# A decoder block with a mixture of experts: the router stage rebuilt by token block, and the base rows given buffers of their own

## The edit

The last output group goes by token block: all 24 products of block 0, then those of block 1, and so on; it waits for the second weight unit before it starts. Transposes of normed blocks and logits of block 0 stand between its blocks, and each block is ranked by itself. The prefix sum takes 4 products in place of 10, and the sum for the busiest expert comes after it. The table covers 128 rows, comes out of the product with rows on partitions (`row_hot` is now the operand whose columns become partitions), and its token part stands ahead of the gate part. Tables for rows past 128 are made in the branch that needs them. The first weight unit is split ahead of the gate table. The base rows have four buffers, and their four stores are issued without waiting for one another. The helper `norm_tile` (ScalarE) holds the former body of the norm loop.

```diff
-        merge_group(9)
-        mem["transpose"] = transpose
+
+        def last_group(t):
+            _, _, c, us = MERGE[9]
+            if t == 0:
+                te.wait_ge(branch_out, 16)
+                te.wait_ge(w_lo_made, us[1] + 1)
+            for i, u in enumerate(us):
+                for kk in range(4):
+                    a = (mT_hi[:, 4 * i + kk, t * P:(t + 1) * P], mT_lo[:, 4 * i + kk, t * P:(t + 1) * P])
+                    m = mm3(bank[:, 4 + t, :], a, wt(u, kk, 0, 512), i == 0 and kk == 0, i == 1 and kk == 3)
+                if i == 1 or t == 0:
+                    m.then_inc(proj_step, 1)
+
+        last_group(0)
+        last_group(1)
+        mem["turn_tile"](te, 0)
+        last_group(2)
+        mem["turn_tile"](te, 1)
+        mem["logits_tile"](te, 0)
+        last_group(3)
 
...
-                    if c == 1 and t > 0:
-                        mem["norm_x2"](ve, t - 1)
+                    if c == 1:
+                        mem["norm_x2"](ve, t)
+                        if t == 2:
+                            mem["route_tile"](ve, 0)
...
-    h2T = sb("h2T", [P, DC, S], 156)
+    h2T = [sb(f"h2T{i}", [P, DC, P], at) for i, at in enumerate((192, 136))]
...
-    row_hot = sb("row_hot", [P, NT * TOPK, S], 68, F32R)
-    entries = sb("entries", [P, NT * TOPK, 3, NE], 102, F32R)
-    table = sb("table", [3 * NE, S], 140)
+    iota_row_i = sb("iota_row_i", [P, P], 19.5, I32)
+    iota_row = sb("iota_row", [P, P], 19)
+    token_parts = sb("token_parts", [P, NT * TOPK, NE], 140, F32R)
...
+    base_rows_of = ybuf + [sb(f"base_rows{i}", [P, D], 156 + 4 * i) for i in range(2)]
...
-        pl.wait_ge(table_out, 1)
+        pl.wait_ge(chosen_made, NT)
         pl.memset(xg[0][:], 0.0).then_inc(xg_cleared, 1)
         pl.memset(xg[1][:], 0.0).then_inc(xg_cleared, 1)
         pl.wait_ge(xg_cleared, 2)
-        pl.wait_ge(tableT_out, 2)
         pl.wait_ge(h2_stored, 16 * NT)
         pl.wait_ge(b_parts_made, 2)
+        pl.wait_ge(table_out, 1)
         token_col(0, 0)
         early(0, 0)
         token_col(1, 1)
+        early(1, 1)
+        pl.wait_ge(table_out, 2)
         late(0, 0)
-        early(1, 1)
...
-            if t >= 1:
-                pl.wait_ge(base_stored[(t - 1) % 2], 16 * ((t + 1) // 2))
-            pl.indirect_dma_start(out_rows, bass.IndirectOffsetOnAxis(row_index[:, t:t + 1], 0), ybuf[t % 2][:], None,
-                                  bounds_check=S - 1, oob_is_err=False, compute_op=ALU.add).then_inc(base_stored[t % 2], 16)
-        pl.wait_ge(base_stored[1], 32)
+            pl.indirect_dma_start(out_rows, bass.IndirectOffsetOnAxis(row_index[:, t:t + 1], 0), base_rows_of[t][:], None,
+                                  bounds_check=S - 1, oob_is_err=False, compute_op=ALU.add).then_inc(base_stored[t], 16)
+        for t in range(NT):
+            pl.wait_ge(base_stored[t], 16)
...
+        mem["turn_tile"](te, 2)
+        mem["logits_tile"](te, 1)
+        mem["turn_tile"](te, 3)
+        mem["logits_tile"](te, 2)
+        mem["logits_tile"](te, 3)
 
         te.wait_ge(moe_consts, 9)
-        te.wait_ge(chosen_made, 1)
-        for t in range(NT):
-            for u in range(t + 1):
-                m = te.matmul(bank[:, 5, t * NE:(t + 1) * NE], (ones if u < t else tri)[:], chosen[:, u, :],
-                              start=u == 0, stop=u == t)
+        te.wait_ge(h2T_out, 6)
+        te.wait_ge(chosen_made, NT)
+        flat = chosen[:].rearrange("p t e -> p (t e)")
+        te.matmul(bank[:, 0, 0:NT * NE], tri[:], flat, start=True, stop=False)
+        for u in range(1, NT):
+            m = te.matmul(bank[:, 0, u * NE:NT * NE], ones[:], flat[:, 0:(NT - u) * NE], start=False, stop=u == NT - 1)
+        m.then_inc(place_made, 1)
         for u in range(NT):
-            m = te.matmul(bank[:, 5, NT * NE:(NT + 1) * NE], ones[:], chosen[:, u, :], start=u == 0, stop=u == NT - 1)
+            m = te.matmul(bank[:, 1, 0:NE], ones[:], chosen[:, u, :], start=u == 0, stop=u == NT - 1)
         m.then_inc(place_made, 1)
 
-        te.wait_ge(gate_rows_made, 1)
-        for t in range(NT):
-            m = transpose(bank[:, 7, t * P:(t + 1) * P], gate_rows[:, t].rearrange("p a c e -> p (a c e)"))
-        m.then_inc(gate_cols_made, 1)
-
-        te.wait_ge(entries_made, 3)
+        def table_of(dst, parts, j):
+            return te.matmul(dst, row_hot[:, j, :], parts, start=j == 0, stop=j == NT * TOPK - 1)
+
+        def token_table(j):
+            return table_of(bank[:, 4, 0:NE], token_parts[:, j, :], j)
+
+        def gate_table(j):
+            return table_of(bank[:, 5, 0:2 * NE], gate_parts[:, j].rearrange("p c e -> p (c e)"), j)
+
+        te.wait_ge(tokens_made, 1)
         for j in range(NT * TOPK):
             te.wait_ge(row_hot_made, j + 1)
-            m = te.matmul(bank[0:3 * NE, 6, :], entries[:, j].rearrange("p c e -> p (c e)"), row_hot[:, j, :],
-                          start=j == 0, stop=j == NT * TOPK - 1)
+            m = token_table(j)
         m.then_inc(table_made, 1)
-        te.wait_ge(table_out, 1)
-        for b in range(SLOTS):
-            m = te.matmul(bank[:, 4, b * 3 * NE:(b + 1) * 3 * NE], table[:, b * P:(b + 1) * P], ident[0:3 * NE, 0:3 * NE],
-                          is_transpose=True, start=True, stop=True)
-        m.then_inc(tableT_made, 1)
+        te.wait_ge(gates_made, 2)
+        for j in range(NT * TOPK):
+            m = gate_table(j)
+        m.then_inc(table_made, 1)
+
+        def turn_gates():
+
+            te.wait_ge(table_out, 2)
+            te.wait_ge(gate_rows_made, 1)
+            for t in range(NT):
+                m = transpose(bank[:, 4, t * P:(t + 1) * P], gate_rows[:, t].rearrange("p a c e -> p (a c e)"))
+            m.then_inc(gate_cols_made, 1)
...
-        te.wait_ge(tableT_out, 2)
-        te.wait_ge(gate_cols_out, 1)
+        te.wait_ge(busiest_made, 1)
         x_transpose(16, 0, 0, True)
 
         def base_rows(t):
 
             if t == 0:
                 te.wait_ge(down_parts_made, 1)
-                te.wait_ge(busiest_made, 1)
+                te.wait_ge(gate_cols_out, 1)
             else:
                 te.wait_ge(base_out, t)
             for n in range(2):
                               start=True, stop=True)
             i.then_inc(base_made, 1)
 
-        gate_up_step(0, 0, 2, act_turn=lambda: x_transpose(16, 1, 2), base=base_rows)
+        def first_turns():
+            turn_gates()
+            x_transpose(16, 1, 2)
+
+        gate_up_step(0, 0, 2, act_turn=first_turns, base=base_rows)
         te.wait_ge(base_out, NT)
...
+        def copy_tile(t):
+            for half in range(2):
+                ac.wait_ge(h2T_made, 2 * t + half + 1)
+                if t >= 2:
+                    ac.wait_ge(logits_made, t - 1)
+                ac.activation(h2T[t % 2][:, 4 * half:4 * half + 4, :],
+                              bank[:, 2 * (t % 2) + half, :].rearrange("p (c q) -> p c q", c=4), ACT.Copy).then_inc(h2T_out, 1)
+
+        norm_tile(0)
+        norm_tile(1)
+        copy_tile(0)
+        norm_tile(2)
+        copy_tile(1)
+        norm_tile(3)
+        copy_tile(2)
+        copy_tile(3)
...
-        ac.wait_ge(tableT_out, 2)
         ac.wait_ge(b_parts_made, 2)
-        for m in range(4):
+        split(0, 0, 0)
+        ac.wait_ge(gate_diff, NT)
+        ac.activation(gate[:], gate[:], ACT.Exp).then_inc(gate_exp, 1)
+        for m in range(1, 4):
             split(0, 0, m)
         rows_hi(0, xT_hi[0])
+        split(0, 0, 4)
+        split(0, 0, 5)
+        ac.wait_ge(gate_cols_made, 1)
+        ac.activation(gate_cols[:], bank[:, 4, :], ACT.Copy).then_inc(gate_cols_out, 1)
         rows_hi(2, xT_hi[1])
-        for m in range(4, GU):
-            split(0, 0, m)
+        split(0, 0, 6)
+        split(0, 0, 7)
 
         def base_copy(t):
             ac.wait_ge(base_made, t + 1)
-            if t >= 2:
-                ac.wait_ge(base_stored[t % 2], 16)
-            ac.activation(ybuf[t % 2][:], yb, ACT.Copy).then_inc(base_out, 1)
+            ac.activation(base_rows_of[t][:], yb, ACT.Copy).then_inc(base_out, 1)
...
                 if m == ACT_ROWS_AT:
+                    if isinstance(s, int) and s == 1:
+                        ac.wait_ge(base_stored[2], 16)
                     rows_hi(4 * s, aT_hi)
...
+    def turn_tile(te, t):
+
+        te.wait_ge(h2_made, t + 1)
+        if t >= 2:
+            te.wait_ge(h2T_out, 2 * t - 2)
+        for half in range(2):
+            for c in range(4):
+                m = te.matmul(bank[:, 2 * (t % 2) + half, c * P:(c + 1) * P],
+                              h2[:, t, (4 * half + c) * P:(4 * half + c + 1) * P], ident[:],
+                              is_transpose=True, start=True, stop=True)
+            m.then_inc(h2T_made, 1)
+
+    def logits_tile(te, t):
+
+        if t == 0:
+            te.wait_ge(router_in, 32)
+        te.wait_ge(h2T_out, 2 * t + 2)
+        for k in range(DC):
```

(177 more changed lines are left out.)

5 lines of the change are left out of this document (2 added, 3 removed).

## The program it belongs to

```python
x = x + merged @ w_out
return x + moe_ffn(rms_norm(x, ffn_norm), w_router, b_router, w_gate_up, b_gate_up, w_down, b_down)

# moe_ffn
logits = (xf @ w_router).astype(jnp.float32) + b_router.astype(jnp.float32)
top_val, top_e = lax.top_k(logits, MOE_TOPK)
gate = jax.nn.softmax(top_val, axis=-1)
...
def run_block(args):
    tok, g, e = args
    xb = x_pad[tok]
    hu = xb @ w_gate_up[e] + b_gate_up[e]
    y = clamped_swiglu(hu) @ w_down[e] + b_down[e]
    return y * g[:, None].astype(y.dtype)
```

## The kernel as it stood

| what | value |
|---|---|
| time, median of 3 runs (lowest to highest) | 1812.99 us (1810.74 to 1815.02) |
| the profiled execution: its time / its span | 1809.07 us / 1806.9 us |
| busy TensorE (PE) / VectorE (DVE) / ScalarE (ACT) | 1685.8 us (93%) / 1370.4 us (76%) / 1139.3 us (63%) |
| 600 to 640 us: PE busy, granted clock by 10 us | 22.80 us of 40; 0.50, 0.62, 0.55, 0.59 |
| 650 to 680 us: PE busy, granted clock by 10 us | 15.87 us of 30; 1.00, 0.66, 0.79 |
| 700 to 800 us: PE busy, granted clock | 100 us of 100; 1.00 |
| logits: 44 recorded products, 589.76 to 598.78 us | 9.02 us |
| last transposes ahead of step 0, and its start | 626.68 us, 633.11 us |

### Its profile

The page is one execution under the profiler, slowest core; times in us unless marked ns, Lnnn a source line. Parts: engine busy times, 40 slices in busy tenths (PEclk is TensorE's granted clock), DMA queues, the critical chain, the costliest instruction groups (busy, mean ns, idle before and its releaser), DMA issues. The chain is left out here.

```text
span 1806.9 us, 23517 instructions
## 1 busy us (share of the span) xinstructions
PE 1685.8 (93%) x8030; PEld 1329.4 (74%) x8030; DVE 1370.4 (76%) x1430; ACT 1139.3 (63%) x1156; POOL 214.8 (12%) x236
## 2 busy tenths in 40 slices
PE   5999887889999669999999999999999999999995
PEld 4658654448887558888888888888888888888884
DVE  3269676552344638999999999999999999999993
ACT  3443456552233247777777777777777777777773
POOL 0000000000000220211121111112111111211110
PEclk9999988689999589999999999999999999999998
DMA  7312200012244378999999999999999999999991
GB/s 227 121 36 56 97 1 24 1 46 95 96 135 181 148 236 311 368 379 365 364 376 375 363 369 377 370 367 376 373 373 367 374 377 365 371 373 369 360 375 24
DMA packets 107202, 468.10 MB, mean 259 GB/s; under 512 B 17595, under 2 KB 19835, under 8 KB 74380
## 3 DMA queue, kind: packets, MB, share of 16 engines
q1 hardware_dynamic: 93696, 442.54, 64.7%
q0 software_dynamic: 11344, 24.32, 5.3%
q10 hardware_dynamic: 2108, 0.53, 0.1%
HBM read 459.82 MB, written 23.11 MB: 267 GB/s over the span
## 5 line engine op out<-in xcount | busy, mean ns | idle before, releaser
L1845 DVE TENSOR_TENSOR lo<-raw,hi 128x2048 fp32r<-128x2048 f32 x384 | 868.6, 2293 | 93.2 <-ACT hi L1661 91.2
L1661 ACT ACTIVATE hi<-raw 128x2048 fp32r<-128x2048 f32 x384 | 732.7, 1917 | 153.2 <-PE bank L1448 151.5
L1446 PE MATMUL bank<-hi,xT_hi 128*128 128x512 f32 x1024 | 407.0, 398 | 10.4 <-issue 6.0
L1448 PE MATMUL bank<-hi,xT_lo 128*128 128x512 f32 x1024 | 401.5, 392 | 0.0
L1447 PE MATMUL bank<-lo,xT_hi 128*128 128x512 f32 x1024 | 400.9, 392 | 0.0
L1446 PEld LDWEIGHTS bank<-hi,xT_hi 128*128 128x128 f32 x1024 | 194.0, 189 | 49.6 <-issue 6.4
L1448 PEld LDWEIGHTS bank<-hi,xT_lo 128*128 128x128 f32 x1024 | 193.6, 189 | 41.3
L1447 PEld LDWEIGHTS bank<-lo,xT_hi 128*128 128x128 f32 x1024 | 194.0, 189 | 38.6
L1446 PE MATMUL bank<-hi,aT_hi 128*128 128x512 f32 x512 | 203.9, 398 | 2.6 <-DVE aT_lo L1850 2.6
L1448 PE MATMUL bank<-hi,aT_lo 128*128 128x512 f32 x512 | 200.0, 391 | 0.0
L1447 PE MATMUL bank<-lo,aT_hi 128*128 128x512 f32 x512 | 199.8, 390 | 0.0
(11 more groups left out here) (281 smaller groups left out, 2015.2 us busy)
## 6 DMA issues: line engine op xcount, KB each, us to landing
raw<-w_gate_up SPq DMA_DIRECT2D x256, 1024.0 KB, 7.5
raw<-w_down SPq DMA_DIRECT2D x128, 1024.0 KB, 7.2
w_raw<-w_in SPq DMA_DIRECT2D x16, 1024.0 KB, 5.1
hankel<-vec_dram POOLq DMA_DIRECT2D x4, 1024.0 KB, 6.3
w_raw<-w_out SPq DMA_DIRECT2D x4, 1024.0 KB, 5.0
x_in<-x SPq DMA_DIRECT2D x4, 512.0 KB, 6.9
x<-x SPq DMA_DIRECT2D x1, 2048.0 KB, 7.6
w_raw<-w_branch_a SPq DMA_DIRECT2D x2, 1024.0 KB, 5.8
```

The costliest lines, as they stand in the source:

```text
L1446: te.matmul(out, a[0], b[0], start=first, stop=False)
L1448: return te.matmul(out, a[1], b[0], start=False, stop=last)
L1661: ac.activation(hi[k][:], raw[slot(s, p, m, RAW)][:], ACT.Copy).then_inc(unit_hi, 1)
L1845: ve.tensor_tensor(lo[k][:], raw[slot(s, p, m, RAW)][:], hi[k][:].bitcast(F32), ALU.subtract).then_inc(unit_lo, 1)
```

## A guess before measuring

TensorE, busy at full clock from 700 us, was taken as the bound, so the gain is step 1's earlier start. Step 0 starting earlier 15, base buffers 10, gates' turn minus 1: 24 us, so 1789 us, range 1780 to 1799 us.

## Measured

New time over old: 0.985, so faster.

| what | before | after |
|---|---|---|
| time, median (lowest to highest) | 1812.82 us (1810.74 to 1815.02, 4 runs) | 1785.60 us (1782.51 to 1786.37, 4 runs) |
| ratio to before, 95% interval | | 0.985 (0.9833 to 0.9868) |
| span of the profiled execution | 1806.9 us | 1780.4 us |
| second weight unit's `lo` part begins | 560.91 us | 561.51 us |
| `chosen` complete for all blocks | 603.39 us | 601.26 us |

The account below looks back on a forecast made before the run.

Parts of the forecast that it names:

- The later steps give nothing back: From step 1 to the end: TensorE stays busy at full clock, so step 1's earlier start is the whole gain.
- The danger that it named: Later steps: weight stream falls behind, sharing DMA with base stores and gathers; 5 us slower, 1818 us; chance of slower 0.03.
- The projection: Last output group before the router: loses first, waiting for the second weight unit, ends near 588 us; `chosen` about 599.5 us.
- The pause for the second weight unit: Before the projection's last group: it would otherwise start about 4.5 us sooner, as the unit's `lo` part comes at 563.2 us.
- The table: Router, from `chosen` to token table: about 7 us left of 16.9 us; table near 606.5 us, 14 us earlier.
- From the table to step 0: Gather, transposes and splits follow as before with one split already done; step 0 starts near 618 us, 15 us earlier.
- Step 0: First expert step: own base buffers give 10 us, turning the gates inside it gives back 1 us.
- Base buffers of their own: In step 0: take away both waits, before the last base product and before step 1, and the half clock: 10 us.
- turning the gates: The gates' turn, now inside step 0, gives back 1 us.

## Afterwards

### Why the prediction was right, and where its terms missed

**The main cause.** The time fell by 27.2 us from two savings that are independent. Base rows with four buffers and stores issued at once, put alone into the kernel before, took 14.7 us off (ratio 0.9919); the rebuilt router stage, left alone by giving the changed kernel its two buffers back, took 13.7 us off (ratio 0.9926). In the two profiles step 0 is 12.0 us shorter (32.06 us, was 44.08 us), and it starts 14.2 us earlier from a common mark, the split of the projection's last weight unit (57.97 us, was 72.20 us). The second difference varies: with the same router stage and two buffers step 0 started 59.59 us after the mark.

**The later steps give nothing back: right.** The prediction held that an earlier start of step 1 is kept to the end, as ScalarE waited for TensorE and not for weights. From step 1 to the end it took 1128.86 us, before 1129.71 us. The danger that it named, a weight stream that falls behind once the pauses are gone, did not come: with the four buffers alone in the kernel before, the later steps took 1127.36 us.

**The projection: cost right, end too early.** The pause for the second weight unit was forecast at 4.5 us and is 4.48 us. The last output group was forecast to end near 588 us, and its last product starts at 590.61 us. `chosen`, which marks the four experts of every token, came at 601.26 us and not at 599.5 us: 2.1 us gained for a forecast of 4 us. What was left out in part is that TensorE starts again below full clock after the pause: its first seven products took 3.10 us, about 1.5 us more than seven did later (the granted clock from 565 to 570 us was 0.80). The weight unit also came 0.6 us later in this execution. Even the 2.1 us are not sure, as the time from the mark to `chosen` was 39.75 to 44.54 us in four kernels that are the same up to there, and 42.48 us before.

**The block order itself is a draw.** With the last group put back to weight unit by weight unit and all else as changed, the kernel took 1784.09 us, not to be told from 1785.60 us. The block order costs the 4.48 us pause. Without it TensorE had only small products between the last group and the expert part, its granted clock fell to 0.50 at 585 us, and a block's logits took 3.46 us in place of 1.87 us. In the profiles step 0 starts 2.2 us earlier with the block order, but four kernels that all have it, and are the same up to `chosen`, differ by 4.8 us there.

**The table: right in size.** From `chosen` to the table that names the token of each row 7 us were forecast; it took 7.77 us, before 16.88 us. This is the largest part of the router's gain, 9.1 us of 14.2. The sixteen one-hot rows took 3.22 us (6.43 us at 512 columns), where 2.5 us were forecast: a quarter of the columns costs half the time. By the traces 4.8 us of the 9.1 us were saved up to the first one-hot row (fewer prefix products), 3.2 us in the one-hot rows and 1.1 us behind them (no copy and no turn of the table); these parts were not tried one by one. The table's token half also comes 7 us ahead of its gate half. When GpSimd's gather had to wait for the gate half as well, the kernel took 1793.44 us, 8 us more, and in the profiles 8.5 us more lay between the first prefix product and step 0.

**From the table to step 0: near.** The same length as before less a little was forecast (11.5 us, was 12.84 us), and it took 10.45 us.

**Step 0: the mis-sized term.** Base buffers of their own were put at 10 us, and turning the gates inside step 0 at 1 us against them, so 9 us; it was 12.0 us. The buffers are the part that was too small: alone in the kernel before they shortened step 0 by 12.7 us (31.36 us), and the changed kernel's step 0 is 0.7 us longer than that. Up to the last base product 7.9 us were saved (24.58 us from the start of step 0, was 32.44 us). From there to step 1 another 4.2 us (7.48 us, was 11.64 us): 2.6 us less pause (3.41 us, was 5.96 us), and 1.6 us as the last products ran at full clock and no longer at the half clock that followed a pause of 7.95 us. Turning the gates took 0.43 us from its start to the next transposes.

**What was not seen: the buffers need the stores to run at once.** The prediction put the saving down to buffers, and for step 0 that is so: with four buffers but each store waiting for the one before, step 0 was just as short (32.08 us). But the kernel took 1797.96 us, 12 us more than the changed kernel, nearly all that the buffers gave: step 1's activation rows use the same memory, VectorE waited 14.36 us for the fourth store, and TensorE paused 7.74 us. With the stores issued at once that wait is 1.45 us.

The sum was 24 us, for 27.2 us measured. Its terms missed in both directions: 2.6 us too much up to the token table (11.2 us, forecast 13.8 us), 1.1 us too little from there to step 0, and 3 us too little in step 0. That the total came so near is in part luck, as these errors cancel in part and some 3 us of the router stage differ from run to run.

### What to carry to other kernels

Measure the gain of a shorter serial stage at the point where the saturated part starts, and check that what the saturated part waits for is its own engine and not a stream. A ring of buffers that is too short for slow stores costs its wait and the clock after it; if more buffers lie in memory that a later step needs, the stores have to be in flight together too, or the wait only moves. When work is taken out from between two large blocks of products, ask what clock the small products that are left will run at.

### What the hardware showed that was not expected

**The same small products at two speeds from run to run.** The last two blocks' logits (32 recorded products) took 3.66 us in the changed kernel's profile, again 3.66 us with its base stores chained, 5.35 us with its base rows put back through two buffers, and 6.88 us where the gather waits for the gates, though these edits act only later; in all four TensorE had paused 1.40 us ahead of the transposes just before. The granted clock from 595 to 600 us was 1.00, 1.00, 0.83 and 0.50, in the same order. The Trainium skill, TensorE: Matmul & The Clock Gate, Part 1: The HAM clock gate, says that the gate passes only two rates, 1.2 and 2.4 GHz, and that its timing is not tied to the kernel, so that the same kernel has a different number of slow products in different runs. These times agree with that. So some 3 us of this router stage (6.88 us less 3.66 us) are chance.

**A tiny copy on GpSimd ends only with VectorE's split.** GpSimd copies a column of 128 x 1 in 0.18 us, but in the changed kernel one takes 1.84 us and ends with VectorE's split (613.49 and 613.45 us). The rows of GpSimd and VectorE:

```profile
609.20 0.18 POOL L1377 COPY tok_col<-tokT 128x1 int32<-128x1 int32 x1 [6.05 <-DVE tokT L1908]
...
611.65 1.84 POOL L1377 COPY tok_col<-tokT 128x1 int32<-128x1 int32 x1
```

```profile
611.17 2.28 DVE L1930 TENSOR_TENSOR lo<-raw,hi 128x2048 fp32r<-128x2048 f32 x1
```

In the kernel where the gather waits for the gates this copy stood ahead of the first gather and took 2.07 us (618.97 to 621.04 us, VectorE's split 618.71 to 620.99 us): the 1.9 us more than its usual 0.18 us are about the 1.5 us by which step 0 came later than the 7 us of the table half explain. No run tried this by itself. The Trainium skill, SBUF — State Buffer, SBUF: two separate sides, says that VectorE operations with two SBUF inputs and GpSimd operations that read SBUF take one pair of ports in turn, each for a whole instruction; the trace agrees.

**Four accumulating stores at once are slower each and faster together.** From issue to landing (shortest, median, longest) of the four stores and one more in the changed kernel, and then in the kernel before:

```profile
DMA to landing us min/median/max: 10.2/11.5/14.8
```

```profile
DMA to landing us min/median/max: 5.7/6.3/12.5
```

From the first issue until the last is done it took 23.4 us in the changed kernel (638.49 to 661.92 us, where VectorE goes on) and 36.4 us with each of the four waiting for the one before (642.31 to 678.68 us).
